# Retention's transposes moved from TensorE to VectorE in a two-block transformer kernel

### What is the reference?

```python
def retention_mixer(q, k, v, g, gn_g, cos, sin):
    q = rope(q.reshape(bsz, L, RET_HEADS, RET_QK_DIM), cos, sin)
    k = rope(k.reshape(bsz, L, RET_HEADS, RET_QK_DIM), cos, sin) * (RET_QK_DIM ** -0.5)
    ...
    inner = jnp.einsum('bnhij,bnjhe->bnihe', jnp.einsum('bnihd,bnjhd->bnhij', qc, kc) * dmat, vc)
    ...
```

### What was edited?

TensorE's transposes `rqkT` and `turn_r` go, with their banks (4 each, which leaves the others' places as they are). VectorE turns both tensors with block transposes from SBUF to SBUF, 16 instructions each, in two calls of eight: `blocks(src, dst, outs, signal)` writes the output partitions of `outs`, from four groups of 32 input partitions each. One instruction handles 32 partitions x 512 elements (2 halves of rows x 8 tiles x 32 columns). The first call for queries and keys stands right behind the rotation, the second behind split 9; for the gated result the first stands behind L2160 and the second behind split 20, ahead of `mask(0, 1)`. TensorE waits for `rqk_turned` ahead of `decay`, and the `decay` products now stand behind both units of `rv` 0. ScalarE no longer copies `rqkT`; it and VectorE compute high and low parts of the gated result from SBUF (`ret_t`) with the gain, eight instructions each, and `br_r` waits for `ret_split`.

```diff
 WORK = (
-    [("rqkT", 4), ("decay", 4), ("qkT", 5), ("scores00", 4), ("ret", 4), ("probsT00", 4), ("scores01", 4), ("turn_r", 4),
+    [("decay", 4), ("qkT", 5), ("scores00", 4), ("ret", 4), ("probsT00", 4), ("scores01", 4),
...
+        ret_t = view(4096, 8, 2 * P)
...
             def turned(block, l, name, i):
 
+                if name == "turn_r":
+                    pe.wait_ge(ret_split, 4 * l + i + 1)
+                    return
...
-                pe.wait_ge(rows_ready, events(1, l, ROWS, 1))
-                transposed("rqkT", R["qk"], 8)
-                half("rv", 0, 0, 10, 0)
-                half("rv", 0, 0, 10, 1)
+                both("rv", 0, 0, 10)
+                both("rv", 0, 1, 10)
+                pe.wait_ge(rqk_turned, 2 * (l + 1))
                 for i in range(4):
                     bank, filled = fill(1, l, "decay", i)
-                    turned(1, l, "rqkT", i // 2)
-                    turned(1, l, "rqkT", 2 + i // 2)
...
-                both("rv", 0, 1, 10)
...
                 gather(0, 0)
-                turn(1, l, "turn_r", R["g"], range(4), lambda i: pe.wait_ge(ret_ready, l + 1))
                 both("gate_r", 1, 1, 20)
...
                 rows("aq", 1, 9, B["q"])
-                for i in range(4):
-                    copy_bank(1, l, "rqkT", i, R["qT"][:, 2 * i:2 * i + 2, :])
...
                 scale_probs(1, l, 0, 1, B["e"])
-                turn_hi(1, l, "turn_r", range(4), yt_hi, 0, [gain("ret") + t for t in range(kd)])
+                act.wait_ge(ret_turned, 2 * (l + 1))
+                for k in range(kd):
+                    last = nc.scalar.activation(yt_hi[:, k, :], ret_t[:, k, :], ACT.Copy,
+                                                scale=vec[:, gain("ret") + k:gain("ret") + k + 1])
+                    if k % 2:
+                        last.then_inc(hi_turned, 1)
...
+                def blocks(src, dst, outs, signal):
+
+                    for o in outs:
+                        for i in range(4):
+                            x = src[32 * i:32 * i + 32, :, :].rearrange("p r (t n) -> p t r n", t=8)
+                            y = dst[32 * o:32 * o + 32, :, :].rearrange("p t (r n) -> p t r n", r=2)
+                            last = nc.vector.transpose(y[:, :, :, 32 * i:32 * i + 32], x[:, :, :, 32 * o:32 * o + 32])
+                    last.then_inc(signal, 1)
+
+                dve.wait_ge(rows_ready, events(1, l, ROWS, 1))
+                blocks(R["qk"], R["qT"], (0, 1), rqk_turned)
                 through(9)
+                blocks(R["qk"], R["qT"], (2, 3), rqk_turned)
...
                 through(11)
-                bank, n = count("work", 1, l, "rqkT", 3)
-                dve.wait_ge(work_filled[bank], n)
...
                 last.then_inc(ret_ready, 1)
+                dve.wait_ge(ret_ready, l + 1)
+                blocks(R["g"], ret_t, (0, 1), ret_turned)
                 through(20)
+                blocks(R["g"], ret_t, (2, 3), ret_turned)
                 mask(0, 1)
...
                 through(22)
-                turn_lo(1, l, "turn_r", range(4), yt_hi, yt_lo, 0, [gain("ret") + t for t in range(kd)])
+                for k in range(kd):
+                    if k % 2 == 0:
+                        dve.wait_ge(hi_turned, count("split", 1, l, "turn_r", k // 2)[1])
+                    last = stt(yt_lo[:, k, :], ret_t[:, k, :], vec[:, gain("ret") + k:gain("ret") + k + 1],
+                               yt_hi[:, k, :].bitcast(F32), ALU.mult, ALU.subtract)
+                    if k % 2:
+                        last.then_inc(ret_split, 1)
```

More of the change, by code:

```diff
@@ L281, in build @@
         ret_ready = sem("ret_ready")
+        rqk_turned = sem("rqk_turned")
+        ret_turned = sem("ret_turned")
+        ret_split = sem("ret_split")
         dt_abs_ready = sem("dt_abs_ready")
```

### What does the profiler show before the change?

The page is one execution under the profiler, slowest core; times in us unless marked ns, Lnnn a source line. Parts: engine busy times, 40 slices in busy tenths (PEclk is TensorE's granted clock), DMA queues, the critical chain, the costliest instruction groups (busy, mean ns, idle before and its releaser), DMA issues.

```text
span 2456.1 us, 30235 instructions
## 1 busy us (share of the span) xinstructions
PE 2443.5 (99%) x11626; PEld 2028.4 (83%) x11626; DVE 1852.8 (75%) x2898; ACT 1279.9 (52%) x1687; POOL 105.5 (4%) x128
## 2 busy tenths in 40 slices
PE   9999999999999999999999999999999999999999
PEld 7888888888888888788888888888888888888887
DVE  8775678778856788788657687877877657597876
ACT  5445654454457544544556665544544567564543
POOL 0000000000000000000100020000000100020000
PEclk9999999999999999999999999999999999999999
DMA  7675456555654556676654564665666644554663
GB/s 255 214 255 174 155 179 198 189 189 189 229 190 140 186 189 195 204 223 197 207 171 141 177 211 150 197 190 187 204 197 200 207 150 150 179 201 159 200 195 123
DMA packets 311390, 463.31 MB, mean 189 GB/s; under 512 B 18432, under 2 KB 208208, under 8 KB 310992
## 3 DMA queue, kind: packets, MB, share of 16 engines
q1 hardware_dynamic: 307280, 452.90, 56.9%
q10 hardware_dynamic: 3968, 8.49, 1.1%
HBM read 457.10 MB, written 4.23 MB: 188 GB/s over the span
## 4 chain that ended last, share of the span: by engine, by line
PE 98%; DMA 1%; ACT 1%; DVE 0%; SPq 0%; issue 0%; DVEq 0%; ACTq 0%
PE acc L684 53%; PE work L684 38%; PE work L691 1%; PE work L891 1%; PE acc L925 1%; PE work L909 1%; PE work L719 1%; DMA raw<-w_in_dram 0%; PE acc L1182 0%; PE work L1081 0%; DMA raw<-ffn_w_dram 0%; PE acc L1181 0%; PE acc L719 0%; PE work L962 0%; ACT w_hi L1229 0%; PE work L768 0%
## 5 line engine op out<-in xcount | busy, mean ns | idle before, releaser
L1727 DVE TENSOR_TENSOR w_lo<-raw,w_hi 128x2048 fp32r<-128x2048 f32 (+1 forms) x416 | 947.9, 2284 | 351.6 <-ACT w_hi L1229 348.9
L1229 ACT CAST w_hi<-raw 128x2048 fp32r<-128x2048 f32 (+1 forms) x416 | 788.2, 1904 | 302.9 <-PE acc L684 110.4
L684 PE MATMUL work<-w_hi,xt_hi 128*128 128x512 f32 x1408 | 549.0, 390 | 4.2 <-DVE xt_lo L1758 4.2
L684 PE MATMUL work<-w_hi,xt_lo 128*128 128x512 f32 x1408 | 548.0, 389 | 0.0
L684 PE MATMUL work<-w_lo,xt_hi 128*128 128x512 f32 x1408 | 547.9, 389 | 0.0
L684 PE MATMUL acc<-w_hi,yt_hi 128*128 128x512 f32 x1088 | 428.5, 394 | 0.0
L684 PE MATMUL acc<-w_hi,yt_lo 128*128 128x512 f32 x1088 | 424.0, 390 | 0.0
L684 PE MATMUL acc<-w_lo,yt_hi 128*128 128x512 f32 x1088 | 423.5, 389 | 0.0
L1887 DVE STREAM_TRANSPOSE field<-field 32x128 f32<-32x128 f32 x1280 | 387.7, 303 | 19.1
L684 PE MATMUL acc<-w_hi,xt_hi 128*128 128x512 f32 (+2 forms) x864 | 336.2, 389 | 0.0
L684 PE MATMUL acc<-w_hi,xt_lo 128*128 128x512 f32 (+2 forms) x864 | 330.4, 382 | 0.0
(11 more groups left out here) (182 smaller groups left out, 1641.6 us busy)
## 6 DMA issues: line engine op xcount, KB each, us to landing
raw<-ffn_w_dram SPq DMA_DIRECT2D x262, 512.0 KB, 4.5
raw<-w_in_dram SPq DMA_DIRECT2D x208, 512.0 KB, 4.5
raw<-w_ffn_in_dram SPq DMA_DIRECT2D x176, 512.0 KB, 4.7
raw<-w_ffn_out_dram SPq DMA_DIRECT2D x88, 512.0 KB, 4.3
raw<-w_branch_dram SPq DMA_DIRECT2D x48, 512.0 KB, 4.3
raw<-w_out_dram SPq DMA_DIRECT2D x32, 512.0 KB, 4.2
bias<-b_gate_dram SPq DMA_DIRECT2D x10, 512.0 KB, 7.7
raw<-w_branch_pool_dram SPq DMA_DIRECT2D x8, 512.0 KB, 4.2
```

Of the source, the lines that this page charges most:

```text
L684: last = nc.tensor.matmul(out, x[:, kt, k], y, start=start and n == 0, stop=stop and n == 2)
L1229: nc.scalar.copy(w_hi[:, slot, 0:n], raw[:, at, 0:n]).then_inc(hi_split[slot], 1)
L1727: nc.vector.tensor_tensor(w_lo[:, at, 0:n], raw[:, at, 0:n], w_hi[:, slot, 0:n].bitcast(F32), ALU.subtract).then_inc(unit_split[slot], 1)
```

### How long did it take before?

| | |
|---|---|
| median of 3 runs | 2457.7 us (2457.47 to 2458.58) |
| the profiled execution | 2458.01 us, span 2456.1 us |
| granted TensorE clock | 0.999 of full speed |
| TensorE busy | 2443.5 us (99%) |
| VectorE busy | 1852.8 us (75%) |
| ScalarE busy | 1279.9 us (52%) |
| mean DMA rate | 189 GB/s |

### Did it help?

The kernel now needs 1.2% more time.

| | before | after |
|---|---|---|
| median | 2457.59 us (4 runs, 2457.29 to 2458.58) | 2487.22 us (4 runs, 2486.64 to 2487.51) |
| ratio | | 1.0118, 95% interval 1.0106 to 1.0130 |
| span of the profiled execution | 2456.1 us | 2485.5 us |
| granted TensorE clock | 0.999 | 0.994 |

The account below looks back on a forecast made before the run. TensorE, busy 99%, was taken to bound the kernel. Costs of 3.8 and 9.5 us a layer, 26.6 us over two layers, on 2457.7 gave 2484.5 us; 8-in-10 range 2471 to 2498.

Parts of the forecast that it names:

- Bound and places: TensorE, busy 99%, pays waits in full; new waits before units 9, 10, 21 and 22 in both layers.
- The price of a transpose: VectorE's 32x512 block transpose takes 0.703 us, 0.716 with the gap; a call of eight takes 5.73 us.
- the copy's row: VectorE's copy of 256 elements takes 290 ns, 0.55 ns per element, which would make 0.527 us a transpose.
- The rivals of a faster and of a slower transpose: VectorE's transpose at 0.527 us gives 2472 us, chance 10%; at 1.225 us gives 2517 us, chance 6%.
- First place: Before `rv`: query and key calls delay splits 9 and 10, costing 3.8 us a layer, 1.75 saved included.
- Second place: At `turn_r`: calls delay mask, softmax and `add_bias`, so unit 22 starts 9.5 us later, 1.90 saved included.
- The clock: TensorE's clock falls in the new waits; half of unit 22 at 1.2 GHz adds 2.7 us: 2490 us, 35%.
- my costed sum: Both places in two layers: 13.3 us a layer, 26.6 us in all, 2484.5 us, clock up; chance 44%.
- TensorE's busy time: TensorE's busy time over the whole kernel should fall by 7 us.
- Hidden and faster: VectorE's transposes are hidden at both places, only the 7.3 us saved on TensorE count: 2450 us, chance 3%.
- the condition that I had named for it: On VectorE, a transposing call displaces no split and no mask that TensorE wants; then 7.3 us are gained.

Follow-up runs that it names:

- Experiments 1 to 3: Changed kernel with only queries and keys on VectorE: 2466.93 us; only the gated result: 2477.37 us; all its instructions, VectorE's list reordered: 2467.70 us.
- experiment 3: Changed kernel with the same instructions, only VectorE's list reordered so transposing calls stand behind more splits and the mask: 2467.70 us, ratio 1.0039.
- Experiment 6: Changed kernel, gated result back on TensorE, query/key calls behind splits 10 and 11, half of unit 12 before attention's query transposes: 2455.05 us, ratio 0.9988.
- experiment 8: Changed kernel with VectorE's list reordered, plus 84 zero matmuls on TensorE between unit 21 and the last probabilities' transposes: 2463.47 us, before 2458.11.

### Why was the prediction right?

**Bound and places.** Right: with TensorE at 99% the waits were paid for, and the new ones stand at units 9 and 10 and around units 21 and 22, in both mixers. Experiments 1 to 3 show that the place sets the price and not the amount.

**The price of a transpose.** Right: 703 ns forecast from the slope of the two-input operations, 703 measured; a call of eight 5.70 to 5.74 us against 5.73. That it is right to the nanosecond is luck: the slope was borrowed from two rows of another operation, and the copy's row gave 527 ns with the gap. The rivals of a faster and of a slower transpose fall with it.

**First place.** 3.8 us forecast, 4.1 measured. Splits 9 and 10 start 8.4 us apart (1243.35 and 1251.76), as worked out. In the first mixer the wait ahead of unit 10 was 1.22 us instead of 2.9, since unit 9 itself ran long at the lower clock (7.3 us from its start to its end, for 5.45) and used up the wait; in the second it was 2.77. Of the 0.3 us that were missing 0.2 are that units 10 and 11 and `decay` take 15.5 us behind the wait and not 15.3.

**Second place.** 9.5 forecast, 9.4 measured: the mask's end at 1333.28, 10.5 us later (forecast 10.4) once the shift of 4.3 is taken off, then ScalarE's chain, then `add_bias`, then unit 22. One step failed without changing the sum: I had TensorE wait 5.7 us ahead of unit 21 for its split, and 4.4 ahead of unit 22. It waited 8.1 us one step earlier, ahead of the gather, for `add_bias` of `gate_r` 0, and only 1.0 and 0.6 us ahead of unit 22: the first chunk of `gate_r` and `pv0` both use accumulator pair 1. I had looked up the pairs for `br_r` and not for the gather. The delay is swallowed, because unit 22 waits for something later.

**The clock.** I had it as a rival at 35% with 2.7 us a layer at unit 22. It is half right: the clock did fall, but not where I put the cost. (The measured 2487.2 lies midway between my costed sum and this rival's 2490, so the total alone speaks for neither.) The windows of the changed kernel (stretch; length, then busy us of TensorE, its weight loads, VectorE, ScalarE, GpSimd; the granted clock; DMA):

```profile
1246.00:1252.00 6.00, 6.00 (x21) 4.77 (x21) 5.84 (x11) 0.69 (x1) 0.00 (x0) 0.75 0.25 95
1252.00:1258.00 6.00, 4.78 (x22) 3.66 (x21) 4.52 (x4) 4.99 (x4) 0.00 (x0) 1.00 0.53 178
...
1336.00:1338.00 2.00, 1.15 (x12) 1.15 (x14) 0.80 (x2) 2.00 (x7) 0.39 (x2) 0.50 0.00 0
1338.00:1340.00 2.00, 2.00 (x11) 1.48 (x8) 0.73 (x1) 2.00 (x3) 1.45 (x1) 0.50 0.00 0
1340.00:1342.00 2.00, 2.00 (x7) 1.57 (x7) 1.56 (x1) 2.00 (x6) 0.00 (x0) 0.71 0.00 0
```

After the 8.1 us wait the clock is at 0.50, that is 1.2 GHz, and back within unit 21. The Trainium skill ("TensorE: Matmul & The Clock Gate", Part 1) has the clock throttled after idleness and released by activity. The trace agrees: 0.50 from 1336 to 1340 us, at the end of the wait and behind it, and 0.71 from 1340 to 1342, with TensorE at work. That fall is swallowed, as I had said of unit 21. The one that counts came after a wait of only 2.8 us in the second mixer (units 10 and 11 in 12.72 us instead of 11.15); I had expected that wait, but no fall behind it. Where the long wait does stand right ahead of a unit that nothing hides, the rival's price was right: 2.6 and 2.9 us a unit in experiment 3.

**TensorE's busy time.** It was to fall by 7 us and rose by 4.0: this sign failed. Behind the waits much ran at the lower clock: unit 9 in 7.3 us in the first mixer, units 10 and 11 in 12.72 in the second, the gather in 1.9 instead of 1.0 and unit 21 in 6.7 and 7.1 instead of 5.5 in both. That is some 8 us, of which only 1.6 reach the total, since a later wait is shorter by the rest.

**The terms that were too small.** My sum was 26.6 us and the spans differ by 29.4. Twice 0.3 at the first place less twice 0.1 at the second, 1.6 for the clock in the second mixer, twice 0.3 for unit 22 behind its wait (5.73 us, not 5.45) and 0.2 that were there before the first mixer make 2.8, which is all of it. That the forecast came this near is in part luck: the falls behind the long waits stood where another wait took them up.

**Hidden and faster.** Ruled out as the change was made. Experiment 6 shows the condition that I had named for it, at the first place: there the calls hold back no split that is wanted, and the saved transposes are worth 3.0 us in all. At the second place no gain was found: with the one wait filled and no fall of the clock, experiment 8 still loses 5.4 us, although its first place gains 0.9 us a layer. It is the one other order that was tried there.

### What carries over to other kernels?

When work moves from the bounding engine to one with 25% idle time, count the idle time between the deadlines in that engine's own queue and not over the span: here calls of 5.7 us went ahead of a split with 0.6 us to spare and of a chain with 1.3. The same instructions a few lines later cost 20 us less, and half of them, with half a unit moved on TensorE too, then gained 3 us. For each consumer look up also who holds its accumulators, and read a wait of a few microseconds on TensorE as possibly more than its length.

### What did the runs show of the hardware?

TensorE's granted clock fell to half after waits as short as 2.6 and 2.8 us, but not after the 2.1 us of the kernel before (at 9.4 us, clock 1.00), and not the same in every place: in the changed kernel it fell behind the first wait of 2.6 us in the first mixer, but in the second mixer not behind the first of 2.6, only behind the second, of 2.8. There it was still at 1.00 when TensorE began again, and fell within 1 us (1.00 from 1984 to 1986 us, 0.54 from 1986 to 1989). With 84 matmuls of zeros in bf16 in the wait it stayed at 1.00 (experiment 8, 1330 to 1343 us), at 0.056 us for each of 128 columns. VectorE's block transpose takes 303 ns for 128 elements and 703 for 512, which is 1.04 ns an element and 170 fixed, the slope of the two-input operations in the kernel before; and it doesn't overlap its neighbour in either kernel: about 13 ns lie between two of them.
